# Expert rows worked in groups of four, with dots and sums spread over the unit and U rows fetched nine ahead

**Profiler page.** The page is one execution under the profiler, slowest core; times in us unless marked ns, Lnnn a source line. Parts: engine busy times, 40 slices in busy tenths (PEclk is TensorE's granted clock), DMA queues, the critical chain, the costliest instruction groups (busy, mean ns, idle before and its releaser), DMA issues.

```text
span 2019.0 us, 18266 instructions
## 1 busy us (share of the span) xinstructions
PE 1510.3 (75%) x4982; PEld 775.3 (38%) x4982; DVE 1348.4 (67%) x3264; ACT 361.5 (18%) x1054; POOL 1126.4 (56%) x1069
## 2 busy tenths in 40 slices
PE   6999676879986776888997777787999744545554
PEld 2444632435434432344444533343445422222221
DVE  1331287846876675965876776884777788777765
ACT  1221121122211120122112121132212111000101
POOL 0000266634576676643566576553557577777775
PEclk9899788989998888998999879898999777777777
DMA  7567599999999999999999999999999999999997
GB/s 272 186 220 270 206 392 410 409 362 366 382 412 408 404 411 413 409 401 364 370 412 411 407 411 412 410 404 365 342 403 411 409 373 371 358 361 360 390 381 290
DMA packets 217389, 744.34 MB, mean 369 GB/s; under 512 B 23140, under 2 KB 40388, under 8 KB 217288
## 3 DMA queue, kind: packets, MB, share of 16 engines
q0 software_dynamic: 147456, 536.94, 68.1%
q1 hardware_dynamic: 69832, 206.24, 26.6%
HBM read 742.04 MB, written 1.05 MB: 368 GB/s over the span
## 4 chain that ended last, share of the span: by engine, by line
PE 55%; DMA 20%; issue 10%; DVE 8%; POOL 5%; ACT 1%; SPq 1%; POOLq 0%; DVEq 0%; ACTq 0%
PE acc L789 24%; PE pmm L533 17%; DMA rows<-in_peer_u_dram,gidx 6%; DMA rows<-in_peer_v_dram,gidx 5%; POOL rows L1100 5%; PE pmm L769 4%; DMA wring<-in_peer_w_q_dram 3%; DMA wring<-in_nsa_w_v_dram 3%; DVE rows L1466 3%; PE pmm L551 2%; DMA wring<-in_w_in_dram 2%; PE psc L575 2%; PE paux L521 1%; DVE x L1488 1%; PE ppo L599 1%
## 5 line engine op out<-in xcount | busy, mean ns | idle before, releaser
L789 PE MATMUL acc<-rows,diag 128*128 128x512 f32 x1408 | 655.3, 620 | 289.2 <-ACT diag L1053 285.2
L1100 POOL DMA_INDIRECT rows<-in_peer_u_dram,gidx x512 | 558.7, 1091 | 358.0 <-PE acc L789 237.8
L1100 POOL DMA_INDIRECT rows<-in_peer_v_dram,gidx x512 | 556.9, 1088 | 286.2 <-issue 145.8
L1466 DVE CUSTOM_DVE_ANT_0 rows<-rows,hn 128x1024 f32<-128x1024 f32 x512 | 616.7, 1223 | 94.1 <-DMA rows<-in_peer_u_dram,gidx 85.8
L533 PE MATMUL pmm<-wring,hT 128*128 128x512 f32 x1024 | 491.5, 622 | 33.7 <-DMA wring<-in_w_in_dram 18.8
L789 PEld LDWEIGHTS acc<-rows,diag 128*128 128x128 f32 x1408 | 273.1, 199 | 627.0 <-issue 569.1
L1488 DVE SCALAR_TENSOR_TENSOR x<-rows,wv,x 128x1024 f32<-128x1024 f32 x160 | 205.5, 1285 | 162.9 <-DMA rows<-in_peer_v_dram,gidx 159.0
L533 PEld LDWEIGHTS pmm<-wring,hT 128*128 128x128 f32 x1024 | 192.7, 200 | 234.9 <-issue 197.9
L769 PE MATMUL pmm<-hT,wring 128*128 128x128 f32 x1024 | 135.7, 297 | 60.7 <-DMA wring<-in_peer_w_q_dram 60.0
L1053 ACT ACTIVATE diag<-ident,wv 128x128 f32<-128x128 f32 x352 | 130.2, 396 | 275.8 <-PE acc L789 250.9
L769 PEld LDWEIGHTS pmm<-hT,wring 128*128 128x128 f32 x1024 | 131.6, 211 | 67.1 <-DMA wring<-in_peer_w_q_dram 63.1
(11 more groups left out here) (232 smaller groups left out, 1154.9 us busy)
## 6 DMA issues: line engine op xcount, KB each, us to landing
wring<-in_w_in_dram SPq DMA_DIRECT2D x96, 1024.0 KB, 10.5
wring<-in_peer_w_q_dram SPq DMA_DIRECT2D x32, 1024.0 KB, 12.2
wring<-in_w_in_dram SPq DMA_DIRECT2D x16, 1040.0 KB, 12.0
wring<-in_w_out_dram SPq DMA_DIRECT2D x16, 1024.0 KB, 10.5
wring<-in_nsa_w_k_dram SPq DMA_DIRECT2D x8, 1024.0 KB, 30.8
wring<-in_nsa_w_v_dram SPq DMA_DIRECT2D x8, 1024.0 KB, 19.3
rows<-in_peer_u_dram,gidx POOLq DMA_INDIRECT x512, 10.3
rows<-in_peer_v_dram,gidx POOLq DMA_INDIRECT x512, 14.1
```

The source lines that it names most:

```text
L789: last = mmul(acc[:, half, :], diag[:, (g * PE_SHARE + k) % NDIAG, :], rows[:, k, 512 * half:512 * half + 512], start=first, stop=True, sk ...
L1100: nc.gpsimd.indirect_dma_start(out=rows[:, k, :], out_offset=None, in_=table.rearrange("l e d -> (l e) d"), in_offset=bass.IndirectOffsetO ...
L1466: V.tensor_tensor_reduce(out=rows[:, k, :], in0=rows[:, k, :], in1=hn[:, (g // PH) % 2, :], scale=1.0, scalar=0.0, op0=ALU.mult, op1=ALU.a ...
```

**Timings so far.**

- time, median of 3 runs: 2020.48 us (2016.72 to 2027.84)
- the profiled execution, its own time: 2020.78 us
- its span in the trace: 2019.0 us
- busy: TensorE matmuls, VectorE, ScalarE, GpSimd: 75%, 67%, 18%, 56%
- mean granted clock of TensorE: 0.868
- moved by DMA: 744.34 MB, 536.94 of it by the gathers
- expert sums on TensorE, 352 rows: 655.3 us busy
- expert sums on VectorE, 160 rows: 205.5 us busy
- dots on VectorE, 512: 616.7 us busy, 1223 ns each
- gathers on GpSimd, 1024: 1115.6 us busy
- chain that ended last: PE 55%, DMA 20%, issue 10%, DVE 8%, POOL 5%

**Computes.**

```python
def block(xb):                                        # peer_ffn, 128 tokens
    q = (xb @ w_q).reshape(PEER_BLOCK, PEER_HEADS, 2, PEER_D_KEY // 2)
    s = jnp.einsum('thpd,pnd->thpn', q, sub_keys).astype(jnp.float32)
    v_half, i_half = lax.top_k(s, k)
    cand = v_half[:, :, 0, :, None] + v_half[:, :, 1, None, :]
    cand_idx = i_half[:, :, 0, :, None] * PEER_N_KEYS + i_half[:, :, 1, None, :]
    top_s, pos = lax.top_k(cand.reshape(PEER_BLOCK, PEER_HEADS, k * k), k)
    expert = jnp.take_along_axis(cand_idx.reshape(PEER_BLOCK, PEER_HEADS, k * k), pos, axis=-1)
    g = jax.nn.softmax(top_s, axis=-1)
    act = jax.nn.gelu(jnp.einsum('td,thkd->thk', xb, u[expert]))
    return jnp.einsum('thk,thkd->td', (g * act.astype(jnp.float32)).astype(x.dtype), v[expert])

for l in range(DEPTH):
    ...
    x = x + merged @ w_out[l]
    h2 = rms_norm(x, norm2_g[l])
    x = x + peer_ffn(h2, peer_w_q[l], peer_sub_keys[l], peer_u[l], peer_v[l])
```

**Change tried.**

- The dots of a unit stand at every second tick of 32 instead of in ticks 0 to 15. GELU argument, tanh and weights are worked for four rows at a time, four times per unit.
- The sum of row n stands at tick 2n + 14. VectorE takes rows 2, 5, 8, 11 and 14 of each unit in the first three steps and none in the last; TensorE takes the others.
- GpSimd alternates: the U gather of row m + 9, then the V gather of row m.
- The mixer's ticks move: it starts 12 ticks later, its matmuls are no longer held back during the sums, the gates' rate is 2 per 3 ticks, and the queries of heads 4 to 7 come after tick 242, behind the key scores of the next step's first units, which move from tick 6 to tick 16 of a unit.
- The top selection is spread over every second tick; the exponential of the softmax is one unit later in the order.

```diff
-PE_SHARE = 11
+GROUP = 4
+DVE_ROWS = (2, 5, 8, 11, 14)
+LEAD = 9
+SUM_AT = 14
+KEYS_AT = 16
+def by_vector(n):
+    return n // (TOPK * PH) < STEPS - 1 and n % TOPK in DVE_ROWS
+SUMS_DVE = [sum(by_vector(m) for m in range(n + 1)) for n in range(TOPK * UNITS)]
+SUMS_PE = [n + 1 - SUMS_DVE[n] for n in range(TOPK * UNITS)]
...
-    q = spread(128, out["x"] + 8, 4, 1)
+    q = spread(64, out["x"] + 8, 4, 1) + spread(64, 242, 4, 1)
...
 # TensorE
-                    if g >= 0 and 19 <= j < 19 + PE_SHARE:
-                        weigh(g, j - 19)
-                    if -2 <= g < UNITS - 2 and j == 6:
+                    n = (tick - SUM_AT) // 2
+                    if tick % 2 == 0 and 0 <= n < TOPK * UNITS and not by_vector(n):
+                        weigh(n)
+                    if -2 <= g < UNITS - 2 and j == KEYS_AT:
                         key_scores(g + 2)
...
 # GpSimd
-                    for t, table in enumerate((peer_u, peer_v)):
-                        for k in range(TOPK):
-                            if t:
-                                pool.wait_ge(dots_done, g * TOPK + k + 1)
-                            elif g:
-                                sums_wait(pool, g - 1, k)
+                for m in range(-LEAD, TOPK * UNITS):
+                    n = m + LEAD
+                    if n < TOPK * UNITS:
+                        if n % TOPK == 0:
+                            g = n // TOPK
+                            pool.wait_ge(top_done, g + 1)
+                            nc.gpsimd.tensor_copy(gidx[:, g % 2, :], eidx[:, g % 2, :]).then_inc(idx_taken, 1)
...
+                        if n >= TOPK:
+                            sums_wait(pool, n - TOPK)
+                        gather(peer_u, n)
+                    if m >= 0:
+                        pool.wait_ge(dots_done, m + 1)
+                        gather(peer_v, m)
...
 # VectorE
-                    if 0 <= g < UNITS:
-                        if j < TOPK:
-                            dot(g, j)
-                        if j == 16:
-                            gelu_argument(g)
-                        if j == 17:
-                            weights(g)
-                        if j >= 16 + PE_SHARE:
-                            weigh(g, j - 16)
-                    if -2 <= g < UNITS - 2 and j == 17:
+                    if 0 <= g < UNITS and j % 2 == 0:
+                        dot(g, j // 2)
+                    if 0 <= g < UNITS and j % 8 == 7:
+                        gelu_argument(g, j // 8)
+                    if 0 <= g < UNITS and j % 8 == 3 and j > 8:
+                        weights(g, j // 8 - 1)
+                    if 1 <= g <= UNITS and j == 3:
+                        weights(g - 1, 3)
+                    n = (tick - 1 - SUM_AT) // 2
+                    if tick % 2 == 1 and 0 <= n < TOPK * UNITS and by_vector(n):
+                        weigh(n)
+                    if -2 <= g < UNITS - 2 and j == KEYS_AT + 1:
                         ahead = top(g + 2)
-                    if -2 <= g < UNITS - 2 and j >= 17:
+                    if ahead is not None and j % 2 == 1:
                         next(ahead, None)
```

More of the change, by code:

```diff
@@ L100 @@
 TICKS = 256
+KEYS_AT = 16
[3 more added lines that the diff above has]
+SUMS_PE = [n + 1 - SUMS_DVE[n] for n in range(TOPK * UNITS)]
 def lower_ticks():
-    out = {"params": 0, "square": 2, "norm": 3, "hT0": 4, "hT1": 6}
-    def free(t):
-        return not 19 <= t % 32 < 19 + PE_SHARE
+    out = {"params": 12, "square": 14, "norm": 15, "hT0": 16, "hT1": 18}
     def spread(n, t, num, den):
@@ L111, in spread @@
         while len(got) < n:
[L112 to L116, removed]
+            acc += num
+            while acc >= den and len(got) < n:
+                got.append(t)
+                acc -= den
             t += 1
@@ L120, in lower_ticks @@
     small = []
-    t = 8
+    t = 21
     for c in range(3):
-        small.append(spread(16, t, RATE_SMALL[0], RATE_SMALL[1]))
+        small.append(spread(16, t, 1, 1))
         t = small[-1][-1] + 1
@@ L130, in lower_ticks @@
     for i in range(4):
-        gate.append(spread(16, t, RATE_GATE[0], RATE_GATE[1]))
+        gate.append(spread(16, t, 2, 3))
         if i == 0:
@@ L148 @@
 HP = 3
-RATE_SMALL = (1, 1)
-RATE_GATE = (3, 2)
 TK = lower_ticks()
@@ L154 @@
 T_NORM2 = TK["x"] + 2
-assert TK["out"][-1] < T_NORM2 and T_NORM2 + 5 < TK["q"][0][0] and TK["q"][0][15] < 197
-assert max(TK["mT"], H0 + HP * (HEADS - 1) + 8) < TICKS and H0 + HP * (HEADS - 1) + 8 <= TK["mT"]
+assert TK["out"][-1] < T_NORM2 and T_NORM2 + 5 < TK["q"][0][0] and TK["q"][0][15] < TICKS - 64 + KEYS_AT
+assert TK["q"][3][15] < 242 and TK["q"][7][15] < TICKS + TK["params"]
+assert H0 + HP * (HEADS - 1) + 8 <= TK["mT"]
 class Lane:
@@ L418, in pmm_free, with sums_wait @@
                 eng.wait_ge(pmm_dve, dve_jobs(n))
-        def sums_wait(eng, g, k):
-            if k < PE_SHARE:
-                eng.wait_ge(sums_pe, g * PE_SHARE + k + 1)
+        def sums_wait(eng, n):
+            if by_vector(n):
+                eng.wait_ge(sums_dve, SUMS_DVE[n])
             else:
-                eng.wait_ge(sums_dve, g * (TOPK - PE_SHARE) + k - PE_SHARE + 1)
+                eng.wait_ge(sums_pe, SUMS_PE[n])
         with nc.Block() as block:
@@ L780, in key_scores, with weigh @@
                     last.then_inc(es_full, 1)
-                def weigh(g, k):
+                def weigh(n):
+                    g, k = n // TOPK, n % TOPK
+                    m = SUMS_PE[n] - 1
                     first = g % PH == 0 and k == 0
@@ L786, in weigh @@
                     pe.wait_ge(row_landed[k], 32 * g + 32)
-                    pe.wait_ge(diag_done, g * PE_SHARE + k + 1)
+                    pe.wait_ge(diag_done, m + 1)
                     for half in range(2):
-                        last = mmul(acc[:, half, :], diag[:, (g * PE_SHARE + k) % NDIAG, :], rows[:, k, 512 * half:512 * half + 512],
+                        last = mmul(acc[:, half, :], diag[:, m % NDIAG, :], rows[:, k, 512 * half:512 * half + 512],
                                     start=first, stop=True, skip_group_check=True)
@@ L793, in _ @@
                 lanes = [Lane(mixer(s), TICKS * (s - 1)) for s in range(STEPS)]
-                for tick in range(-TICKS, TICKS * STEPS):
+                for tick in range(-TICKS, TICKS * STEPS + SUM_AT):
                     g, j = tick // 32, tick % 32
-                    if g >= 0 and 19 <= j < 19 + PE_SHARE:
-                        weigh(g, j - 19)
-                    if -2 <= g < UNITS - 2 and j == 6:
+                    n = (tick - SUM_AT) // 2
+                    if tick % 2 == 0 and 0 <= n < TOPK * UNITS and not by_vector(n):
+                        weigh(n)
+                    if -2 <= g < UNITS - 2 and j == KEYS_AT:
                         key_scores(g + 2)
@@ L1038, in final, with gelu_tanh, diagonal @@
                     for b in range(NB):
-                        yield (2, TICKS + 2)[b]
+                        yield (SUM_AT, TICKS + SUM_AT)[b]
                         act.wait_ge(x_done, STEPS - NB + b + 1)
                         deviation(STEPS, b, 0)
[L1043 to L1053, removed]
+                def gelu_tanh(g, q):
+                    c = slice(GROUP * q, GROUP * q + GROUP)
+                    act.wait_ge(gin2_done, TOPK // GROUP * g + q + 1)
+                    A(gt[:, g % 2, c], gin[:, g % 2, c], ACT.Tanh, scale=GELU_S).then_inc(gt2_done, 1)
+                def diagonal(n):
+                    g, k = n // TOPK, n % TOPK
+                    m = SUMS_PE[n] - 1
+                    act.wait_ge(w_ready, TOPK // GROUP * g + k // GROUP + 1)
+                    if m >= NDIAG:
+                        act.wait_ge(sums_pe, m - NDIAG + 1)
+                    A(diag[:, m % NDIAG, :], ident[:, :], ACT.Copy, scale=wv[:, g % 2, k:k + 1]).then_inc(diag_done, 1)
                 def softmax_exp(g):
@@ L1059, in _ @@
                 lanes = ([Lane(mixer(s), TICKS * (s - 1)) for s in range(STEPS)] + [Lane(final(), TICKS * (STEPS - 1))])
-                for tick in range(-TICKS, TICKS * STEPS + 8):
+                for tick in range(-TICKS, TICKS * STEPS + 24):
                     g, j = tick // 32, tick % 32
-                    if 0 <= g < UNITS:
-                        if j == 17:
[L1064 to L1068, removed]
+                    if 0 <= g < UNITS and j % 8 == 1 and j > 8:
+                        gelu_tanh(g, j // 8 - 1)
+                    if 1 <= g <= UNITS and j == 1:
+                        gelu_tanh(g - 1, 3)
+                    n = (tick + 1 - SUM_AT) // 2
+                    if tick % 2 == 1 and 0 <= n < TOPK * UNITS and not by_vector(n):
+                        diagonal(n)
+                    if -1 <= g < UNITS - 1 and j == 5:
+                        softmax_exp(g + 1)
                     for lane in lanes:
@@ L1083, in _, with gather @@
                                allow_small_or_imprecise_dtypes=True).then_inc(zeroed, 1)
```

(72 more changed lines are left out.)

**Outcome.** The edit cost 0.71% of the run time.

The changed kernel takes 2038.25 us (median of five runs, 2036.69 to 2040.53); beside it the kernel before took 2025.01 us (five runs, 2016.72 to 2027.84). The ratio is 1.0071, with a 95% interval of 1.0042 to 1.0099: slower by 0.7%, where 1965 us had been forecast. The profiled execution has a span of 2034.9 us, against 2019.0.

The account below looks back on a forecast made before the run. The prediction took the kernel to be bound by its gathers, with only stretches of too few transfers to be won. 2020 - 15 (start) - 30 (step boundaries) - 10 (end) = 1965 us, 1915 to 2025 in 8 of 10 cases.

Parts of the forecast that it names:

- The premise: Whole kernel: 744 MB at 411 GB/s take 1811 us; some 210 us have too few transfers under way and can be won.
- The start: Before the gathers stream: first dot sooner, half the query matmuls behind it, V following each dot; about 15 us less.
- The step boundaries: Three stretches at step ends: alternating U and V with spread sums keeps the stream from draining; 30 us less in all.
- The end: Last step: V gathers not waiting for sixteen U gathers, VectorE's five sums per unit moved to TensorE; about 10 us less.
- The held issues: Last step, 128 pairs: running dots may stall one issue of each pair by 0.5 us, 64 us, giving 2040 us.
- the small chance: Whole kernel: chance of 0.18 that it gets slower by over 0.5%.

**Why the prediction was wrong.**

The forecast was 1965 us (1915 to 2025) and faster with a chance of 0.72; the kernel got slower by 0.7%, 2038 us against 2025.

**The premise.** It said that the stretches under 411 GB/s have too few transfers under way, and that a better order of gathers would win part of them. The stretches were read rightly, their limits were not. In the last step the limit is GpSimd, which makes the descriptors: with an issue or in the fixed gap of 0.30 us after it, it is occupied 97 to 99% of the time in both kernels. In the mixed stretches the DMA is full at 406 to 411 GB/s in both. An order that fills GpSimd's waits cannot help where GpSimd has none, nor where the DMA is full.

**The start, 15 us less.** The forecast was that the first dot comes sooner, with half of the query matmuls behind it, and that V gathers follow each dot. Mechanism right, nothing kept. The first dot ran at 244.3 instead of 264.6 us, the first V gather went at 251.9 instead of 266.7 us and the 33rd gather 10 us earlier; but the 97th went 7 us later and the 257th at the same time (708.5 before, 707.7 after). From 320 us on the full DMA gives the same in both (411 and 410 GB/s, then 404 and 403), and by 420 us both have moved 126 MB: what one stream gains there the mixer's loads lose.

**The step boundaries, 30 us less.** The forecast was that alternating gathers, with the sums spread out, keep the stream from draining where a step ends. This step failed: the stretch at a step's end became a few GB/s slower (378 for 383). What was spared was a stop of 11 to 12 us per step before sums that stand behind the query matmuls, and around it the DMA had given 407 GB/s all the same. The dip itself has another cause, at least in part: the compression weights, read in runs of 1 KB, which take 29 to 31 us to land against 9 us for other 1 MB loads (before, 19 to 31 us against 10 to 12). TensorE's queue waits for them in its order, and after it everything else. The longest stops of the gathers were 17 to 19 us per step before and 20 to 24 us after. Read as 8 KB runs, the same bytes made the kernel before 1.5% faster and the changed one 0.8% faster than each had been; some of the dip stayed (394 and 385 GB/s).

**The end, 10 us less.** The forecast was that the last step profits from V gathers that no longer wait for sixteen U gathers and from VectorE's five sums going to TensorE. It got 7 us longer: 4 us from the last step's first gather to its last, and 3 us behind that. From the issue of the last gather to the end it takes 21.3 us instead of 18.2: TensorE, now alone with the sums, does the last ten rows at 1.74 us each, slower than the last V gathers come at 1.24 us. Leaving VectorE its sums in the last step shortened that to 16.6 us, but cost more before it: 28 issues of the last step were then held by sums, and the kernel took 2044.2 us.

**The held issues, nothing in the sum.** The prediction named the mechanism that decided, that a gather's issue ends only after the running dot, and gave it the small chance; in the sum that gave 1965 us it stood at nothing. It also had the reason, that back-to-back dots line up with the issues, and the traces bear it out. Of the dots that start within 1.4 us of another dot, 113 of 383 held an issue before and 22 of 66 after, about a third; of those that stand alone, 82 of 129 before and 280 of 446 after, nearly two thirds. A dot alone is no worse in the new order, but there are three times as many of them. What it had wrong was where the extra time falls and what was already there: 64 us in the last step were feared, one of each pair of gathers held by 0.5 us. Measured are 69 held by 128 dots, 38 us, of which the kernel before already had 52 and 26 us; and with VectorE's sums gone from there the last step's issues grew only from 1.09 to 1.10 us in the mean. In the steps before, they grew from 1.09 to 1.16 us.

**The main cause of the outcome.** The kernel got 13 us slower because more of the gathers' issues on GpSimd are held by dots on VectorE. The change cut GpSimd's waits by 44 us and lengthened its issues by 53 us. Issues held by dots rose from 186 to 299, and their lost time from 102 to 175 us; the time lost under VectorE's weighted sums stayed at 24 us (39 issues, then 49). With each dot replaced by a plain sum of the row, as long on VectorE but with one input and no row written back, the issues fell to 0.97 us in the changed kernel and 0.98 us in the one before, the last step rose from about 360 to 409 GB/s in the changed kernel and to 393 to 409 in the one before, and the times were 1992 us for the changed kernel and 1990 us for the one before: 46 and 34 us less, and equal within what can be measured. Replaced in the last step only, the changed kernel took 2002 us. So the miss has two parts. Start, boundaries and end, forecast to bring 55 us, bring nothing even where no dot holds an issue (the new order is 1.6 us slower there); the rest, 13 us less 1.6, is the issues that dots hold.

The hold comes with the dot's second large input in SBUF and not with its written row alone: none of 15 issues that began under an addition of the same size and length, which also writes a full row but has one input in TensorE's accumulator, took over 0.94 us. That is read from traces; no kernel was run with such a dot.

The Trainium skill, SBUF — State Buffer, section "Who interferes with whom", says that VectorE and GpSimd share a pair of SBUF ports under an exclusive lock, and that a reduce never takes it on trn2. The runs agree for the reduce: an issue that began 0.07 us into one took its 0.94 us, and none of 707 that began under one was long. The same page, under "SBUF: two separate sides", says that a VectorE operation with two SBUF inputs takes the pair only against a GpSimd operation that reads SBUF, and that whichever starts first keeps it for the whole instruction while the other blocks; the traces agree in kind for the dot and for VectorE's weighted sum, with the issue, which reads its row numbers from SBUF, ending 0.81 us after the dot. "Who interferes with whom" also infers that such an operation leaves descriptor making alone; for the gathers here the measurement decides, and it says that their issue is held, 1481 times in 1504.

**What to carry over.**

When a software gather's issue has a mean above its undisturbed length (here 1.09 against 0.94 us before the change), look at what VectorE was running when each long one began; spreading VectorE's work evenly between the gathers can make more of them collide than bunching it. Add up issue time and gaps in each stretch before counting a low GB/s as room for more transfers: with 97 to 99% of GpSimd's time taken, as here, a shorter issue is what helps. Whether a stop in one queue costs anything is read from the DMA's rate around it: stops of 12 us at 407 GB/s were worth nothing. And a dip at a regular place may be one slow load at the head of an in-order queue; compare the time to landing of loads of equal size.

**What the runs showed of the hardware.**

- A gather of 128 rows of 4 KB is issued in 0.94 us plus a gap of 0.30 us. At that pace, 0.524 MB in 1.24 us, GpSimd could feed 423 GB/s (an estimate from these two times). With undisturbed issues the last step of the changed kernel gave 409 GB/s at a DMA share of 1.03, and its rows took 12.3 us to land in the median instead of 6.4: the DMA had become the limit, at the rate that gathers and loads together also reach (409 to 411).
- A product dot of 128x1024 with both inputs in SBUF (1.223 us) holds an issue that begins under it, and so does a weighted sum (1.285 us); a reduce of the same size (1.216 us) does not, nor does an addition with one input in TensorE's accumulator (1.23 us), though it writes a full row.
- The granted clock of TensorE in the last step rose from 0.70 to 0.95 and 0.97 with all sixteen sums of a unit on it, spread out, and was 0.74 and 0.79 with the same order and VectorE's five sums put back; the time did not follow it, since the gathers set it.
- In the changed kernel the two kinds of compression loads, 1 MB each in runs of 1 KB, took 31 and 29 us to land; in runs of 8 KB they took 20 and 8 us.
